# Gathering one expert's columns at a time in the first expert pair of a two-block kernel

**Profiler page.** How to read it: one execution, slowest core, us unless ns; L and a number is a source line. 1 busy time by engine, 2 the same in 40 slices (tenths; PEclk the granted TensorE clock), 3 DMA queues, 4 the chain that set the end, 5 groups by cost and what they waited for, 6 DMA issues and landing times.

```text
span 1808.2 us, 21174 instructions
## 1 busy us (share of the span) xinstructions
PE 1664.3 (92%) x8679; PEld 974.6 (54%) x8679; DVE 587.6 (32%) x1059; ACT 472.3 (26%) x870; POOL 251.8 (14%) x118
## 2 busy tenths in 40 slices
PE   7999999989999898898988979889799999999998
PEld 5897586653343432434324333243286558878886
DVE  4986784540110201102002020020176460260074
ACT  4466725310000100001001000010155433353242
POOL 0004511000000000000000000000060574106430
PEclk9999999999999999999999999999999999999999
DMA  9434045359999999999999999999910105203121
GB/s 340 136 131 129 1 163 212 146 221 428 429 427 427 428 428 429 429 428 429 429 428 428 428 428 429 429 428 428 415 67 1 47 8 122 94 11 111 61 109 47
DMA packets 65598, 484.25 MB, mean 268 GB/s; under 512 B 10268, under 2 KB 17909, under 8 KB 39807
## 3 DMA queue, kind: packets, MB, share of 16 engines
q1 hardware_dynamic: 65535, 483.36, 66.0%
HBM read 480.94 MB, written 2.41 MB: 267 GB/s over the span
## 4 chain that ended last, share of the span: by engine, by line
PE 76%; DMA 17%; DVE 3%; issue 2%; ACT 2%; POOL 1%; POOLq 0%; DVEq 0%; SPq 0%; ACTq 0%
PE psum L549 23%; PE psum L1909 18%; DMA ring<-in_expert_w_down 13%; PE psum L1929 7%; PE psum L1891 4%; PE psum L1938 3%; DMA ring<-in_expert_w_gu 3%; PE psum L1547 2%; PE psum L2873 2%; PE psum L701 2%; PE psum L666 2%; PE psum L679 2%; PE psum L2554 2%; PE psum L2569 1%; PE psum L1680 1%
## 5 line engine op out<-in xcount | busy, mean ns | idle before, releaser
L1909 PE MATMUL psum<-ring,work_area 128*64 128x512 f32 x2032 | 444.6, 594 | 31.7 <-DMA ring<-in_expert_w_gu 24.1
L1909 PEld LDWEIGHTS psum<-ring,work_area 128*64 128x64 f32 x2032 | 146.8, 137 | 322.8 <-issue 277.0
L1929 PE MATMUL psum<-ring,work_area 128*64 128x512 f32 x1024 | 231.4, 606 | 17.1 <-DMA ring<-in_expert_w_down 15.6
L2008 DVE TENSOR_TENSOR work_area<-psum,work_area 128x512 f32<-128x512 f32 x32 | 20.6, 685 | 590.0 <-ACT work_area L1970 590.0
L1929 PEld LDWEIGHTS psum<-ring,work_area 128*64 128x64 f32 x1024 | 73.5, 139 | 164.0 <-issue 141.8
L1970 ACT ACTIVATE work_area<-psum 128x512 f32<-128x512 f32 x32 | 17.4, 594 | 481.1 <-PE psum L1909 481.1
L2164 POOL TENSOR_TENSOR hn<-x_res,ring 128x1024 f32<-128x1024 f32 x3 | 9.0, 3018 | 887.8 <-DVE x_res L2015 887.8
L2073 POOL TENSOR_TENSOR block_lo<-ring,part_hi 128x1024 fp32r<-128x1024 f32 x35 | 86.3, 2474 | 140.9 <-ACT part_hi L2066 140.6
L549 PE MATMUL psum<-h_hi,part_hi 128*128 128x512 f32 x240 | 93.7, 391 | 1.0 <-DVE hn L820 1.0
L2015 DVE TENSOR_TENSOR x_res<-psum,x_res 128x512 f32<-128x512 f32 x64 | 44.3, 692 | 154.8 <-PE psum L1938 154.8
L549 PE MATMUL psum<-h_hi,block_lo 128*128 128x512 f32 x240 | 93.4, 389 | 0.0
(11 more groups left out here) (499 smaller groups left out, 2695.9 us busy)
## 6 DMA issues: line engine op xcount, KB each, us to landing
ring<-in_expert_w_gu SPq DMA_DIRECT2D x127, 2048.0 KB, 26.9
ring<-in_expert_w_down SPq DMA_DIRECT2D x64, 2048.0 KB, 20.5
ring<-in_w_in SPq DMA_DIRECT2D x12, 2048.0 KB, 8.7
extra<-in_w_mod SPq DMA_DIRECT2D x4, 1536.0 KB, 10.5
ring<-in_w_out SPq DMA_DIRECT2D x3, 2048.0 KB, 13.7
ring<-in_ca_wkv SPq DMA_DIRECT2D x2, 2048.0 KB, 13.4
hn<-in_w_mod SPq DMA_DIRECT2D x2, 1536.0 KB, 6.8
x_res<-in_x SPq DMA_DIRECT2D x2, 1024.0 KB, 14.6
```

The lines of the kernel that those rows point to most:

```text
L1909: ins = pe.matmul(psum[h * 64:(h + 1) * 64, c, :], xsT[:, k, e * CAP:(e + 1) * CAP], w[:, (2 * c + h) * BANK:(2 * c + h + 1) * BANK], star ...
L1929: ins = pe.matmul(psum[n * 64:(n + 1) * 64, 6, :], hidT[b][:, j, h, :], w[:, j, n * BANK:(n + 1) * BANK], start=(q == 0 and j == 0), stop= ...
```

**Starting point.**

| | us |
|---|---|
| time, median of 3 runs | 1810.89 (1809.91, 1810.89, 1815.26) |
| the profiled execution, whole | 1810.0 |
| its span, first to last instruction | 1808.2 |
| PE busy, sum over the span | 1664.3 (92%) |
| DVE, ACT, POOL busy | 587.6, 472.3, 251.8 |
| expert stage, first gather to last add's matmuls | 388 to 1312 |

**Task.**

```python
N_EXPERTS, D_MODEL, SEQ, D_FF_EXPERT = 16, 1024, 512, 2048

def ec_moe(h, router_w, w_gu, w_down):
    cap = EC_CAPACITY_FACTOR * n // N_EXPERTS            # 64 tokens for each expert
    aff = softmax(einsum('bnd,de->bne', h, router_w))
    gates, idx = lax.top_k(swapaxes(aff, 1, 2), cap)
    xs = h[idx]                                          # each expert's 64 rows of h
    def expert(xe, wgu, wd):
        ga, up = split(xe @ wgu)                         # 1024 -> 2 x 2048
        return (silu(ga) * up) @ wd                      # 2048 -> 1024
    ys = map(expert, (xs, w_gu, w_down)) * gates
    return zeros(n, d).at[idx].add(ys)
```

**Patch.** Pair 0 is taken out of the loops of ACT and DVE and written out, as it was on PE. In it the gather is done for one expert at a time, with 64 columns in a matmul instead of 128:

- First expert: block by block in the order of the products, `FIRST_ORDER`. Two blocks are gathered, then the first product runs; ahead of each further product the next block is gathered. The blocks stand in banks 4 and 5 by turns, and ACT and DVE copy them by turns (`first_gather_act`, `first_gather_dve`).
- Second expert: four blocks into bank 7 between the first expert's last gate-and-up product and its transposes, four more between the transposes and the first `w_down` product (`second_blocks_pe`). ACT copies all eight (`second_gather_act`) after its copy of the transposed activations.
- The four transposes of the gates (`turn_gates_pe`) move from the place behind the gather to the start of the second expert.

The other seven pairs do what they did; their semaphore counts are shifted. The core of the diff:

```diff
+        def early_block_pe(n):
+            if n >= 2:
+                pe.wait_ge(xsT_sb[n % 2], n // 2)
+            o = psum[:, GATHER[n % 2], n // 2 * CAP:(n // 2 + 1) * CAP]
+            first_gather_pe(FIRST_ORDER[n], 0, o).then_inc(xsT_full, 1)
...
+        def first_gather_pe(k, e, o):
+            for t in range(T):
+                ins = pe.matmul(o, hn[:, t, k * P:(k + 1) * P], sel[:, t, e * CAP:(e + 1) * CAP], start=(t == 0), stop=(t == T - 1))
+            return ins
...
+        def second_blocks_pe(ks):
+            for k in ks:
+                ins = first_gather_pe(k, 1, psum[:, SECOND_BANK, k * CAP:(k + 1) * CAP])
+            return ins
...
+        def first_gate_up_pe():
+            early_block_pe(0)
+            for n, k in enumerate(FIRST_ORDER):
+                if n + 1 < KD:
+                    early_block_pe(n + 1)
+                pe.wait_ge(xsT_sb[n % 2], n // 2 + 1)
+                gate_up_pe(0, k, 0, True, FIRST_ORDER)
+            second_blocks_pe(range(0, KD // 2))
...
             for e in range(2):
+                if first and e == 1:
+                    pe.wait_ge(xsT_sb[0], 5)
+                    turn_gates_pe(0)
+                if not (first and e == 0):
+                    for k in range(KD):
+                        gate_up_pe(e, k, p, first, range(KD))
                 for b in range(2):
                     pe.wait_ge(hid_ready, 4 * p + 2 * e + b + 1)
                     for j in range(4):
                         ins = pe.transpose(psum[:, TURN[b], j * P:(j + 1) * P], hid[:, b, j::4], ident)
                     ins.then_inc(hidT_full, 1)
+                if first and e == 0:
+                    second_blocks_pe(range(KD // 2, KD)).then_inc(xsT_full, 1)
...
+        def second_gather_act():
+            act.wait_ge(xsT_full, KD + 1)
+            for k in range(KD):
+                ins = act.activation(xsT[:, k, CAP:], psum[:, SECOND_BANK, k * CAP:(k + 1) * CAP], ACT.Identity,
+                                     scale=gain["norm_ffn_g"][:, k:k + 1])
+            ins.then_inc(xsT_sb[0], 1)
...
+            pair_select_dve(0)
+            first_gather_dve()
+            pair_dve(0, True)
+            with dve.Fori(0, PAIRS - 1) as p:
+                pair_select_dve(p + 1)
+                gather_dve(p + 1)
+                pair_dve(p + 1)
```

More of the change, by code:

```diff
@@ L1899, in pair_pe, with gate_up_pe @@
             ins.then_inc(selgT_full, 1)
-            pe.wait_ge(xsT_sb[0], p + 1)
-            pe.wait_ge(xsT_sb[1], p + 1)
-            for e in range(2):
[L1904 to L1912, removed]
+        def gate_up_pe(e, k, p, first, order):
+            w = piece(12 * e + k, p, first)
+            for c in range(4):
+                for h in range(2):
+                    ins = pe.matmul(psum[h * 64:(h + 1) * 64, c, :], xsT[:, k, e * CAP:(e + 1) * CAP],
+                                    w[:, (2 * c + h) * BANK:(2 * c + h + 1) * BANK],
+                                    start=(k == order[0]), stop=(k == order[-1]), skip_group_check=True)
+            piece_done(ins, 12 * e + k, first)
@@ L1958, in y_done, with first_gather_act @@
             eng.wait_ge(slot_free[s], use)
-        def experts_act():
[L1961 to L1977, removed]
+        def first_gather_act():
+            for n in range(0, KD, 2):
+                k = FIRST_ORDER[n]
+                act.wait_ge(xsT_full, n + 1)
+                act.activation(xsT[:, k, 0:CAP], psum[:, GATHER[0], n // 2 * CAP:(n // 2 + 1) * CAP], ACT.Identity,
+                               scale=gain["norm_ffn_g"][:, k:k + 1]).then_inc(xsT_sb[0], 1)
@@ new lines, in second_gather_act, with gather_act @@
+        def second_gather_act():
[4 more added lines that the diff above has]
+            ins.then_inc(xsT_sb[0], 1)
+        def gather_act(p):
+            act.wait_ge(xsT_full, KD + 2 * p)
+            v = psum[:, GATHER[0], :].rearrange("p (k c) -> p k c", k=4)
+            for k in range(4):
+                ins = act.activation(xsT[:, k, :], v[:, k, :], ACT.Identity, scale=gain["norm_ffn_g"][:, k:k + 1])
+            ins.then_inc(xsT_sb[0], 1)
@@ new lines, in pair_act @@
+        def pair_act(p, first=False):
+            for e in range(2):
+                gu_done(act, p, e)
+                for b in range(2):
+                    act.activation(silu_g[:, b, :], psum[:, b, :], ACT.Silu).then_inc(silu_ready, 1)
+                act.wait_ge(hidT_full, 4 * p + 2 * e + 1)
+                act.activation(hidT[0].rearrange("p j h c -> p (j h c)"), psum[:, TURN[0], :],
+                               ACT.Identity).then_inc(hidT_sb[0], 1)
+                if first and e == 0:
+                    second_gather_act()
+                y_done(act, p, e)
+                for n in range(2):
+                    act.activation(ypair[e * 64:(e + 1) * 64, n * BANK:(n + 1) * BANK], psum[n * 64:(n + 1) * 64, 6, :],
+                                   ACT.Identity).then_inc(y_sb, 1)
```

106 lines of the change are left out of this document (66 added, 40 removed).

**Effect.** Run time stayed within half a per cent, up by 0.22%.

The changed kernel takes 1814.75 us (median of 14), the kernel before 1811.22 (median of 14, run beside it): a ratio of 1.0022, 95% interval 1.0014 to 1.0029. That is 3.5 us more, where 3.3 were forecast. It is inside the 0.3% that was called no change, and its interval leaves no doubt of the sign.

The account below looks back on a forecast made before the run. The DMA weight stream bounds the expert stage. PE's delay at piece 16 gives +1.6 us, one slow clock stretch makes it +3.3: 1813.3 by the profiled execution, forecast as 1813.7 us, range 1809.5 to 1817.5.

Parts of the forecast that it names:

- The bound: Expert stage, from 402 us: DMA engines full with weight pieces, 4.90 us each; PE time counts only through the stream.
- piece 16: Weight piece waiting for the first `w_down` piece's slot: issued at 436.35, flowing at 437.9, stream 1.6 us later than before.
- piece 32: Weight piece waiting for the second pair's first product: due and flowing at 516.3, 518.0 with one slow stretch.
- The price of a narrow record: Gathers of the first pair: a 64-column record takes 0.113 us, as with 128 columns, because weights set the pace.
- The price of a change of width: Between gathers and products on PE: going from full-width to 64-wide weights and back costs 0.09 us a change.
- The start: First pair: first product at 389.9, 6.8 us earlier; ninth piece issued at about 393.7, no DMA hole at 396.
- The turn: First expert, between gate-and-up products and `w_down`: gathers and transposes take 8.4 us, so `w_down` starts at 432.5, 5.3 later.
- The sum: Whole kernel: +1.6 us with no slow stretch, +3.3 with one, +5.0 with two; one likeliest, 1813.7 us.
- The clock: Stretches at granted clock 0.50, 1.7 us each, counted as cases; one likeliest, by four of seven at the pair's start.
- second rival: Clock falls in the new gathers, in the turn's 8.4 us around the transposes: +6.7 to +10 us; chance 0.10.
- Half the columns, half the time: First pair's gathers: a 64-column record takes 0.057 us, gathers 7.2 us shorter, total 1804.9 to 1806.5; chance 0.07.
- A late ACT: At the start, an ACT table load of 1.28 before the first copy: PE up to 0.9 later, +2.5 to +4.2.

Follow-up runs that it names:

- the earlier tables: DVE builds the next pair's selection tables while PE multiplies by `w_down`: in the kernel before 1810.90 us, ratio 0.9996; in the changed kernel 1814.29 us, ratio 1.0020.
- the late start: Changed kernel with all eight narrow blocks of the first expert gathered ahead of the first product: 1818.82 us, ratio 1.0045 to the kernel before.
- `gather_twice`: Changed kernel with the second expert's narrow gather done twice, 64 records before and 64 behind the first expert's transposes: 1821.40 us, ratio 1.0061 to the kernel before.
- the late start with the second gather added: Kernel before, whole full-width gather first, plus 64 unused 64-column records around the first expert's transposes: 1813.60 us, ratio 1.0011.

**Why the prediction was right.**

**The bound.** Right: the stream is full from its start to its end but for the holes at piece 16 and, slightly, at piece 32; the earlier tables in the kernel before, 1.6 us less waiting of PE at each of seven pair ends, moved nothing.

**The price of a narrow record.** Right, and the step on which all hung: 32 records took 3.62 where 0.113 each gives 3.62. While they and the transposes between them ran, the weight loads (PEld, the second figure) were busy all the time:

```profile
427.00:433.00 6.00, 6.00 (x56) 6.00 (x55) 1.98 (x3) 1.08 (x2) 0.00 (x0) 1.00 0.97 363
```

That fits weight loads that set the pace; no run took them away. The gap formula of the Trainium skill ("TensorE: Matmul & The Clock Gate", "Back-to-back issue gap") would have given an estimated half of that; the page's own reservation about weight loads is what the rows bear out. The price of a change of width was read from the earlier trace rows, where the weights change from 128 rows to 64; a change from 128 columns to 64, as here, cost a little more.

**The start.** The first product was forecast at 389.9 and came at 389.86; the issue of piece 9 at 393.7 came at 395.4, because the first product ran at the low clock. That hole of DMA is filled all the same, since the first piece's own load lasted to about 396.

**The turn.** `w_down` was forecast at 432.5 and started at 434.5: 1.7 of it is the low clock (5.35 against 3.65); a block and its product took 4.62 (395.14 to 399.76) instead of 4.54, six times, and the two halves of the gather gave back 0.2. The issue of piece 16 (436.35) came at 438.36, that of piece 32 (514.8, or 516.5 with one slow stretch) at 516.90.

**The sum.** The total is right, but it came about at another place than the forecast said. With the forecast's 1.5 us from issue to flow, piece 16 flowed at 439.9 where the kernel before needed it at 436.3: the first hold put the stream back by 3.6 us, not 1.6. Piece 32 was then due at 518.3 and flowed at 518.4, so the second hold added 0.1 to 0.3 us, the latter by the dent. Together that is the 3.8 by which the two spans differ. The forecast had let one slow stretch raise 1.6 to 3.3 at piece 32; it raised it at piece 16.

**The clock.** One slow stretch was counted, by the rate at which the later pairs' gathers show it, and one came ahead of piece 32, but not where it was looked for. It stood in the first product. In one profiled execution each, four of the five kernels that begin with narrow blocks and have nothing ahead of them show a low clock in the first blocks or the first product (the changed one, with the earlier tables, without the second gather, with the late start); `gather_twice` does not (first product 3.65 from 388.58), nor do the two with unused matmuls ahead, nor do those that begin with full-width blocks. Of the three profiled kernels with the whole gather of full width at the start one shows it (the late start with the second gather added, 8.85 us from the gather's start to the gates' instead of 7.22). So narrow blocks after a wait seem to make it likelier, on few executions; they are neither its only cause nor certain to bring it. The prediction's second rival may have had the right mechanism in the wrong place: at the turn, where it looked for it, the clock held even with twice the records. The +3.3 thus agrees with the measured 3.5 in part by luck: its terms, 1.6 for PE's work and 1.7 for one slow stretch, are about the right size, but the stretch was put at the second pair's start, and there, in the profiled execution, the clock did not fall (gather 7.41). The rate from which it was counted had nothing to do with the stretch that came.

**The rivals.** Half the columns, half the time: refuted by the blocks' rows. A clock lost at the turn: it was not lost in the second expert's gather in any profiled execution. A late ACT: the copy of the first block started at 389.09 and took 0.31, as summed.

**What to carry to other kernels.**

Before a stream's start is moved forward, look for the next place at which it waits for a slot: an earlier start is worth only what the consumer can keep ahead there, and work that is added between the two places is paid in full. Splitting a gather by columns doubles its price where the weight loads set the pace; splitting it by blocks, at full width, gives the same early start for the changes of width alone, some 0.3 us a block here. And a stretch in which PE is busy without a gap can still run at the lower clock: 64 narrow records after a wait took 12.3 us here instead of 7.2, so read the granted clock beside the busy time.

**What the runs showed of the hardware.**

- Float32 records with 128x128 weights took 0.112 to 0.113 us with 128 and with 64 columns to move, and 0.116 with 96; at a granted clock of 0.50 records of 64 columns took 0.21.
- In the late start, a gather of 64 narrow records, without a gap, ran at 0.50 of the clock from 1.8 us after its start to its end, 10.5 us on; at the turn, after full-rate products, 32 and 32 such records ran at 1.00, and so did 64 and 64.
- A change from 64-wide to 128-wide weights cost 0.11 us (a product before a block 3.59, before a product 3.48), the change back 0.13 (a block 1.03, eight records 0.90); ahead of weights of 64 rows it was the 0.09 of the earlier trace rows.
